# Two input tiles and the last pass: the FFN multiplies the unscaled input, the norm's scale goes on the gate

## The chip, the cores and the metric

The kernel runs on all 8 cores of one Trainium2 chip; a core works alone, on a quarter of one of the two batch rows, and no core waits for another. The metric is device time in microseconds of the slowest core. The engines of a core are named as in the profile: PE (TensorE matmul), PEld (its weight load), DVE (VectorE), ACT (ScalarE), POOL (GpSimd) and SP (SyncE); POOLq and SPq issue the transfers.

## The reference

One decoder layer over x of 2 x 8192 tokens and 1024 channels, in float32: a half-step SwiGLU FFN, a mixer, and a second half-step FFN, each between two RMSNorms.

```
def rms_norm(x, g):
    y = x * rsqrt(mean(x * x, axis=-1) + RMS_EPS)
    return y * g
def swiglu(x, w_gu, w_down):
    gate, up = split(x @ w_gu, 2)
    return (silu(gate) * up) @ w_down
x = x + 0.5 * rms_norm(swiglu(rms_norm(x, pre1), w_gu1, w_down1), post1)
y = hybrid_mixer(rms_norm(x, mix_pre), ...)      # RG-LRU groups and sliding-window attention, then @ w_o
x = x + rms_norm(y, mix_post)
x = x + 0.5 * rms_norm(swiglu(rms_norm(x, pre2), w_gu2, w_down2), post2)
```

The factor rsqrt(mean + eps) is one number per token, so `(x * s * g) @ W` is `s * ((x * g) @ W)`.

## The kernel before

**Tiles and passes.** Activations lie channel-major: a tile is 512 tokens, held as 8 chunks of 128 channels x 512 tokens. A core runs 18 FFN steps s. Steps 0 and 1 (its first two tiles) run as one interleaved pair pass, because each weight block is loaded and cast once for both; steps 2 to 17 are one pass each. Beside the FFN of pass s the kernel places, in small pieces, the mixer work of earlier tiles and the norm of tile s+1. Pass 17 is the last: it has no mixer work beside it, and its input tile is the one that the output projection of pass 16 completes.

**One FFN step.** `gu(s, j)`, for j of 0 to 21, is a turn of 16 matmuls: 8 for the gate's 128 columns (L639) and 8 for the up's (L645), each 128x128 weights against a 128x512 chunk of `hnf`, the normed input in bf16. Two pairs of PSUM banks alternate, by the turn number `gu_turn`. The gate's bank is read by ACT (tanh, L810) and by DVE ((tanh + 1) * gate, L1044); the up's bank by DVE (L1050), which writes `act`. So turn n+2 may write the gate's bank once the L1044 of turn n is through, and the up's bank once its L1050 is through. Then `down(s, m)`, m of 0 to 7, is 22 matmuls each (L669), after which ACT copies and squares the result (L819, L831) and PE adds up the squares for the post-norm (`sum_y`, L657).

**The pre-norm of a tile f** is `sq` (ACT squares of the 8 chunks of the tile, L870), `fin` (PE sums them over channels with a matmul by ones, L688; then ACT makes `rs` = exp(-0.5 ln(mean + eps)), L883 and L886), and `nr` (DVE: x times gain times rs, into `hnf`, L1129). `gu(s, 0)` waits for each chunk of `hnf`.

**The order.** `schedule()` makes one list of pieces by sorting: the base list of a pass (its gu and down) stands at whole numbers, and each other piece at the number that `PLACES` gives it. Every engine walks the same list and executes those pieces in which it has a part, strictly in that order; semaphores do the rest. A number in `PLACES` thus moves a piece on all engines at once, on PE and on the queues too. Before the pair pass stand, in fixed order, the loads, squares, `fin` and `nr` of tile 0; the pieces for tile 1 stand around `gu(0, 0)`.

**The start.** SP issues the input of tiles 0 and 1 as four loads of 1 MB (L1488). POOL casts FFN weights on their way into a ring of 5 slots (`cast_load`, L1284): the first two blocks at once, three more when tile 1's second half has landed, then the identity and the gate blocks of the recurrence (`ident`, `wgb`, L1407 and L1408). SP stores each cast block back for later passes (L1426) and, ahead of the pair pass, loads two chunks of tile 2 (L1485).

**The end of pass 16.** PE runs down(16, 6), op 0, op 1, down(16, 7), op 2 to op 7 (the output projection of the last mixer tile, `op`, 8 matmuls each, L625), `fin o` (L688), the last post-norm sum of pass 16 (`yend`), `fin f 17`, and then `gu(17, 0)`. After `fin o`, DVE's `or` scales each chunk (L1238) and adds it to the residual (L1242), which completes a chunk of tile 17; its square, its sum and its `nr` follow. `yn 16` on ACT makes the post-norm's scale of pass 16 between gu(17, 0) and gu(17, 1), and DVE's `yr 16` applies it during pass 17.

Of the kernel before, what the change touches and what calls it, by code (L numbers as in the profile page):

```python
# [13 lines left out]
D = 1024  # L14
# [27 lines left out]
        "sq f": [-18.625, -15.304, -9.911, -8.764, -7.09, -6.297, -6.058, -2.592], "fin f": [-2.59], "nr f":  # L42
        [-21.033, -2.949, -0.331, .14], "sq f 2": [-0.526, 8.665, 43.085, 44.473, 45.017, 48.313, 51.973, 52.353],
# [132 lines left out]
}  # L176

# [166 lines left out]
def side_groups(order):  # L344

    out = []
    for p in order:
        if p[0] in ("fin", "lp", "q", "gp", "op", "tr", "pv"):
            out.append(p)
        elif p == ("down", 1, 1):  # L350
            out.append(("ysum", 1))
        elif p[0] == "lg":
            out += [("gr",) + p[1:], ("gi",) + p[1:]]
        elif p[0] in ("k", "v"):
            out += [p, (p[0] + "p",) + p[1:]]
# [22 lines left out]
scan hst yc osq sqa ysa oq mx ngm esd ex ese den rec pn dn2 ob c8a c8d nsk zero""".split()  # L378
# [14 lines left out]
def emit(nc, known):  # L393
# [39 lines left out]
    with contextlib.ExitStack() as stack:  # L433
# [39 lines left out]
        oneb = sb("oneb", [128, 1], F32)  # L473
        lnhb = sb("lnhb", [128, 1], F32)
# [128 lines left out]

        def mixed(i):
# [10 lines left out]
        def tensor(pe):  # L615
# [33 lines left out]
            def sum_y(s, m):  # L649
# [7 lines left out]
                pe.matmul(y_bank(s)[:], lhsT=ones[:], rhs=sqy_of(s, m), start=(m == 0),  # L657
# [25 lines left out]
            def fin(kind, t):  # L683
                terms = norm_terms(kind, t)
# [119 lines left out]
        def scalar(ac):  # L804
            def gu(s, j):
                n = gu_turn[s, j]
                ac.wait_ge(*S["gate"][s, j])
# [4 lines left out]
            def down(s, m):  # L812
# [6 lines left out]
                ac.activation(out=y_of(s, m), in_=bank[:], func=AF.Copy)  # L819
                if s < 2:  # L820
# [12 lines left out]
            def yn(s):  # L833
                ac.wait_ge(*S["yq"][s, y_terms(s)[-1][0]])
                if s == 1:
                    b = side_bank("ysum", 1)
                    ac.activation(out=rs_o[:], in_=y_bank(1)[:], func=AF.Ln, scale=1.0 / D,
                                  bias=eps4b[:, 0:1]).then_inc(*free[b]("ysum", 1))
# [3 lines left out]
                if s:  # L842
                    ac.wait_ge(*S["ya"][s - 1 if s > 2 else 0, 7])
                ac.activation(out=rs_y[:], in_=ps[7][:], func=AF.Ln, scale=1.0 / D,
                              bias=eps4b[:, 0:1]).then_inc(*S["lny"](s))
# [3 lines left out]
            def sq(kind, t, m):  # L849
# [18 lines left out]
                if m == 6 and not alone(kind, t):  # L868
                    ac.wait_ge(*S["sqa"][kind, t, 0])
                ac.activation(out=square_of(kind, t, m), in_=src, func=AF.Square).then_inc(*S["osq"](kind, t, m))  # L870

            def fin(kind, t):
                ac.wait_ge(*S["side"]["fin", kind, t])
                b = side_bank("fin", kind, t)
                rs = rs_of(kind)
# [162 lines left out]
        def vector(ve):  # L1038
            cw = lambda c, kk: vec[:, V_CONVW + c * 4 + kk:V_CONVW + c * 4 + kk + 1]

            def gu(s, j):
                ve.wait_ge(*S["sig"][s, j])
# [51 lines left out]
            def nr(kind, t, q):  # L1094
                if q == 0:
# [560 lines left out]
```

## Time and profile before

| | |
|---|---|
| median of the 3 runs shown | 2865.61 us |
| lowest and highest of them | 2574.72 and 3043.89 us |
| span of the profiled execution, slowest core (core 5) | 2573.2 us |
| the profiled execution's own time | 2574.7 us (the run that lies 1.5 us above that span) |
| spans of the 8 cores in it | 2557.9 to 2573.2 us |
| PE busy | 2478.1 us, 96% of the span, 11810 matmuls |
| DVE, ACT, POOL busy | 1623.3, 1456.7, 208.2 us |

The page's chain of work that ended last is PE for 86% of the span: the kernel is a row of matmuls with few holes. The 40 slices show where PE is less than full: the first slice, and the last three. A time on the timeline is the microsecond of the span at which a group of instructions starts; the number behind it is how long the group lasts.

### The profile page before, as it was taken

How to read it: one execution, taken by the hardware profiler on the slowest of the kernel's cores; microseconds unless marked ns; L12 is line 12 of the kernel's file. 1: busy time of each engine (PE TensorE's matmuls, PEld its weight loads, DVE VectorE, ACT ScalarE, POOL GpSimd, SP SyncE). 2: the span in 40 equal slices, each digit the busy share in tenths (PEclk: the TensorE clock that was granted, in tenths of full speed). 3: DMA queues.
4: the chain of work that ended last, by engine and by line, in shares of the span. 5: the costliest groups of instructions: out<-in, count | busy, mean ns of one | idle time of the engine just before them, and what ended most of it. 6: DMA issues, size and time to landing. Idle time of an engine off the chain costs nothing.

```text
span 2573.2 us, 41205 instructions; the slowest of 8 cores (2557.9 to 2573.2 us)
## 1 busy us (share of the span) xinstructions
PE 2478.1 (96%) x11810; PEld 1120.4 (44%) x11810; DVE 1623.3 (63%) x2633; ACT 1456.7 (57%) x2430; POOL 208.2 (8%) x241
## 2 busy tenths in 40 slices
PE   6999999999999999999998999999999999899897
PEld 2444444444444444444443444444444444344343
DVE  4331877565656666665664877787776778577352
ACT  3112585646464737373736676685775758568421
POOL 1011000000000000000000000002232312000000
PEclk9999999999999999999999999999999999899898
DMA  9776776666767676777876767575657665475454
GB/s 212 157 157 148 164 186 176 177 175 177 189 182 194 184 195 180 194 179 216 200 218 182 204 217 197 171 219 174 203 162 240 187 201 187 138 239 160 136 166 128
DMA packets 179338, 474.17 MB, mean 184 GB/s; under 512 B 27760, under 2 KB 40176, under 8 KB 176176
## 3 DMA queue, kind: packets, MB, share of 16 engines
q1 hardware_dynamic: 138656, 356.67, 45.0%
q0 software_dynamic: 40464, 114.87, 20.4%
q8 instruction: 103, 1.69, 0.3%
q14 instruction: 115, 0.94, 0.1%
HBM read 454.72 MB, written 86.77 MB: 210 GB/s over the span
## 4 chain that ended last, share of the span: by engine, by line
PE 86%; DMA 5%; DVE 4%; issue 2%; ACT 2%; DVEq 0%; SPq 0%; ACTq 0%; POOL 0%; POOLq 0%
PE ps L639 25%; PE ps L669 24%; PE ps L645 24%; PE ps L625 9%; DMA s_X<-xs 1%; PE ps L703 1%; PE ps L688 1%; DVE s_y L1088 1%; PE ps L751 1%; PE ps L763 1%; DMA s_X<-z_save,s_table 1%; DMA s_ring<-bgu,s_table 1%; DVE s_hnm L1129 0%; DMA s_ring<-bwin 0%; DMA s_ring<-bgu 0%
## 5 line engine op out<-in xcount | busy, mean ns | idle before, releaser
L639 PE MATMUL ps<-s_hnf,s_ring 128*128 128x512 bf16 x3168 | 757.0, 381 | 20.6 <-DVE s_hnf L1129 8.1
L645 PE MATMUL ps<-s_hnf,s_ring 128*128 128x512 bf16 x3168 | 751.8, 380 | 0.0
L669 PE MATMUL ps<-s_act,s_ring 128*128 128x512 bf16 x2992 | 660.5, 379 | 0.5 <-DMA s_ring<-bd 0.5
L810 ACT ACTIVATE s_sg<-ps 128x512 f32<-128x512 f32 x396 | 235.1, 594 | 439.0 <-PE ps L639 432.8
L639 PEld LDWEIGHTS ps<-s_hnf,s_ring 128*128 128x128 bf16 x3168 | 306.8, 98 | 399.5 <-issue 43.3
L645 PEld LDWEIGHTS ps<-s_hnf,s_ring 128*128 128x128 bf16 x3168 | 310.9, 98 | 376.6 <-issue 5.7
L669 PEld LDWEIGHTS ps<-s_act,s_ring 128*128 128x128 bf16 x2992 | 291.9, 98 | 352.6 <-issue 5.6
L1044 DVE SCALAR_TENSOR_TENSOR s_sg<-s_sg,ps 128x512 f32<-128x512 f32 x396 | 271.3, 685 | 273.1 <-ACT s_sg L810 271.5
L1050 DVE TENSOR_TENSOR s_act<-ps,s_sg 128x512 bf16<-128x512 f32 x374 | 258.8, 692 | 75.9 <-PE ps L645 50.0
L870 ACT ACTIVATE s_sqn<-s_X 128x512 bf16<-128x512 f32 x248 | 150.5, 625 | 107.3 <-DVE s_X L1092 73.5
L625 PE MATMUL ps<-s_hnm,s_ring 128*128 128x512 bf16 x832 | 192.1, 379 | 4.3 <-DVE s_hnm L1129 3.4
L819 ACT ACTIVATE s_y<-ps 128x512 f32<-128x512 f32 x136 | 80.2, 590 | 120.6 <-PE ps L669 119.6
L625 PEld LDWEIGHTS ps<-s_hnm,s_ring 128*128 128x128 bf16 x832 | 80.6, 98 | 104.1 <-issue 8.5
L1129 DVE SCALAR_TENSOR_TENSOR s_hnf<-s_X,s_vec,s_rs_n 128x512 bf16<-128x512 f32 x136 | 93.7, 747 | 38.3 <-ACT s_rs_n L886 37.2
L1088 DVE SCALAR_TENSOR_TENSOR s_y<-s_y,s_gh,s_rs_y 128x512 f32<-128x512 f32 x136 | 99.9, 745 | 28.4 <-ACT s_rs_y L847 28.3
L1069 DVE TENSOR_TENSOR s_sqn<-s_sqn 128x1024 bf16<-128x1024 bf16 x100 | 68.7, 687 | 75.0 <-ACT s_sqn L870 74.7
L892 ACT ACTIVATE s_xl<-ps 128x512 f32<-128x512 f32 x64 | 37.6, 596 | 134.3 <-DVE s_xl L1136 88.4
L1144 DVE SCALAR_TENSOR_TENSOR s_xc<-s_xl,s_vec,s_xc 128x512 f32<-128x512 f32 x128 | 96.0, 750 | 11.0 <-DVE s_xc L1144 0.5
L1129 DVE SCALAR_TENSOR_TENSOR s_hnm<-s_X,s_vec,s_rs_n 128x512 bf16<-128x512 f32 x120 | 82.8, 747 | 28.3 <-ACT s_rs_n L886 28.1
L810 ACT ACT_TABLE_LOAD x68 | 87.2, 1283 | 22.7 <-PE ps L639 21.7
L625 PE MATMUL ps<-s_hnf,s_ring 128*128 128x512 bf16 x360 | 85.5, 385 | 9.3 <-DMA s_hnf<-hn_save,s_table 9.3
L1297 POOL DMA_INDIRECT s_ring<-bgu,s_table x66 | 68.6, 1039 | 272.1 <-PE ps L645 118.8
(171 smaller groups left out, 2215.0 us busy)
## 6 DMA issues: line engine op xcount, KB each, us to landing
s_ring<-bgu SPq DMA_DIRECT2D x286, 512.0 KB, 4.6
s_ring<-bd SPq DMA_DIRECT2D x208, 352.0 KB, 3.4
s_ring<-bwin SPq DMA_DIRECT2D x114, 256.0 KB, 3.6
s_X<-xs SPq DMA_DIRECT2D x80, 256.0 KB, 4.0
z_save<-s_X SPq DMA_DIRECT2D x32, 512.0 KB, 5.6
s_ring<-wgu POOLq DMA_DIRECT2D x22, 512.0 KB, 7.6
bgu<-s_ring SPq DMA_DIRECT2D x22, 512.0 KB, 5.5
bgu<-wgu POOLq DMA_DIRECT2D x22, 512.0 KB, 8.2
```

The costliest lines, as they stand in the source:

```text
L625: ins = pe.matmul(bank[:, 0:rhs.shape[2]], lhsT=slot(key)[:, kk * 128:(kk + 1) * 128], rhs=rhs[:, kk, :], start=(kk == 0), stop=(kk == 7))
L639: ins = pe.matmul(bg[:], lhsT=w[:, kk * 256:kk * 256 + 128], rhs=hnf[s % 2][:, kk, :], start=(kk == 0), stop=(kk == 7))
L645: ins = pe.matmul(bu[:], lhsT=w[:, kk * 256 + 128:kk * 256 + 256], rhs=hnf[s % 2][:, kk, :], start=(kk == 0), stop=(kk == 7))
L669: ins = pe.matmul(bank[:], lhsT=w[:, kk % HJ * 128:(kk % HJ + 1) * 128], rhs=act_of(s, kk), start=(kk == 0), stop=(kk == NJ - 1))
L810: ac.activation(out=sg[n % 2][:], in_=ps[2 * (n % 2)][:], func=AF.Tanh, scale=0.5).then_inc(*S["sig"](s, j))
L819: ac.activation(out=y_of(s, m), in_=bank[:], func=AF.Copy)
L870: ac.activation(out=square_of(kind, t, m), in_=src, func=AF.Square).then_inc(*S["osq"](kind, t, m))
L1044: ve.scalar_tensor_tensor(out=sg[n][:], in0=sg[n][:], scalar=1.0, in1=ps[2 * n][:], op0=ALU.add, op1=ALU.mult).then_inc(*S["gmul"](s, j))
L1050: ve.tensor_tensor(out=act_of(s, j), in0=ps[2 * n + 1][:], in1=sg[n][:], op=ALU.mult).then_inc(*S["act"](s, j))
L1088: ve.scalar_tensor_tensor(out=yt, in0=yt, scalar=gh[:, g + n:g + n + 1], in1=(rs_o if s == 1 else rs_y)[:], op0=ALU.mult, op1=ALU.mult).th ...
L1129: ve.scalar_tensor_tensor(out=dst, in0=src, scalar=vec[:, col + kk:col + kk + 1], in1=rs_of(kind)[:], op0=ALU.mult, op1=ALU.mult).then_inc ...
L1144: ve.scalar_tensor_tensor(out=x_c[:], in0=xl[:, c, kk:kk + NT], scalar=cw(c, kk), in1=x_c[:], op0=ALU.mult, op1=ALU.add).then_inc(*S["cv"] ...
```

## The change

The norm of tiles 0, 1 and 17 is no longer applied to the FFN's input (`LATE` = 0, 1, 17).

- `hnf` of these tiles is x times the gain only: on DVE, from the loaded input, for tiles 0 and 1; on ACT, in front of each square, for tile 17.
- `gu_open(s)` takes the place of the first turns and of `fin f`: chunk by chunk, as the chunks come, PE multiplies for turns 0 and 1 together (tile 1: turn 0 alone), and adds the squares' sum of the chunk before. In pass 17 turn 2 follows in two side banks.
- DVE multiplies the gate's result by rs into SBUF (`gmul`), ACT takes tanh of that, DVE makes (tanh + 1) * gate (`gb`) and times up (`act`): three DVE operations of a turn in place of two. The `act` of a turn is placed behind the `gmul` of the next turn.
- The missing factor on the up side cancels in the post-norm, but for its epsilon: ACT makes a term from the sum of squares (`floor_of`, an Identity between Ln and Exp), and PE adds it with one matmul more to each of the three post-norm sums.
- `PLACES`: squares of tile 1 around gu(0, 0); the first two loads and squares of tile 2 late in the pair pass; op 2 to op 7, `fin o`, `or` 0 to 6 and the squares 0 to 3 of tile 17 ahead of down(16, 7).
- POOL casts the third weight block when tile 0 has landed, and `ident` and `wgb` late in the pair pass.

The sorted list, around the two places, is: "sq 1 0 to 3, nr 1 0, nr 1 1, gu 0 0, gu 0 1, nr 1 2, sq 1 4 to 7, nr 1 3, fin 1, gu 1 0, gu 0 2, gu 1 1", behind the whole of tile 0's squares and `fin f 0`; and "down 16 6, op 0 to op 7, fin o, or 0 to 5, sq 17 0, or 6, sq 17 1 to 3, down 16 7, or 7, sq 17 4 to 7, yend 16, fin 17, gu 17 0, yn 16, gu 17 1, yr 16 0, gu 17 2, yr 16 1, gu 17 3".

```
...
+            def gu_open(s):
+                for j in opening(s):
+                    pe.wait_ge(*loaded(("gu", s, j)))
+                    if gate_before(s, j):
+                        pe.wait_ge(*gate_before(s, j))
+                        pe.wait_ge(*up_before(s, j))
+                sums = open_group("fin", "f", s)
+                terms = norm_terms("f", s)
...
+                for kk in range(8):
+                    pe.wait_ge(*(S["xg"][s, kk] if s >= 16 else S["hn"]["f", s, kk]))
+                    for j in opening(s):
+                        for n, name in enumerate(("gate", "up")):
+                            ins = pe.matmul(ps[2 * (gu_turn[s, j] % 2) + n][:],
+                                            lhsT=slot(("gu", s, j))[:, kk * 256 + n * 128:kk * 256 + n * 128 + 128],
+                                            rhs=hnf[s % 2][:, kk, :], start=(kk == 0), stop=(kk == 7))
...
+                    if kk:
+                        add(kk - 1)
+                add(7).then_inc(*S["side"]("fin", "f", s))
+                if s == 17:
+                    w = slot(("gu", s, 2))
...
             def gu(s, j):
                 n = gu_turn[s, j]
+                if s in LATE:
+                    ac.wait_ge(*S["gmul"][s, j])
+                    if s > 1 and j < 2:
+                        ac.wait_ge(*S["yq"][s - 1, y_terms(s - 1)[-1][0]])
+                    elif n >= 2:
+                        ac.wait_ge(*S["gb"][gu_at[n - 2]])
+                    ac.activation(out=tanh_of(n % 2), in_=sg[n % 2][:], func=AF.Tanh, scale=0.5).then_inc(*S["sig"](s, j))
+                    return
...
+                if kind == "f" and t in LATE and t >= 16:
...
+                    ac.activation(out=hnf[t % 2][:, m, :], in_=src, func=AF.Copy,
+                                  scale=vec[:, col:col + 1]).then_inc(*S["xg"](t, m))
                 ac.activation(out=square_of(kind, t, m), in_=src, func=AF.Square).then_inc(*S["osq"](kind, t, m))
...
+                if kind == "f" and t in LATE:
+                    ac.activation(out=rs[:], in_=ps[4 + b][:], func=AF.Ln, scale=1.0 / D,
+                                  bias=epsb[:, 0:1]).then_inc(*S["lnf"](t))
...
+                    ac.activation(out=floor_of(t), in_=ps[4 + b][:], func=AF.Identity, scale=EPS / 32,
+                                  bias=floorb[:, 0:1]).then_inc(*free[b]("fin", kind, t))
+                    ac.wait_ge(*S["lnf"][t])
+                    ac.activation(out=rs[:], in_=rs[:], func=AF.Exp, scale=-0.5).then_inc(*S["rs"](kind, t))
...
+            def late_gate(s, j):
+                ve.wait_ge(*S["gate"][s, j])
+                if j == 0:
+                    ve.wait_ge(*S["rs"]["f", s])
...
+                ve.tensor_tensor(out=sg[n][:], in0=ps[2 * n][:], in1=rs_of("f", s)[:],
+                                 op=ALU.mult).then_inc(*S["gmul"](s, j))
+
+            def late_act(s, j):
+                n = gu_turn[s, j] % 2
+                ve.wait_ge(*S["sig"][s, j])
+                ve.scalar_tensor_tensor(out=sg[n][:], in0=tanh_of(n), scalar=1.0, in1=sg[n][:],
+                                        op0=ALU.add, op1=ALU.mult).then_inc(*S["gb"](s, j))
+                ve.wait_ge(*S["up"][s, j])
...
+                ve.tensor_tensor(out=act_of(s, j), in0=bank[:], in1=sg[n][:], op=ALU.mult).then_inc(*S["act"](s, j))
...
             def gu(s, j):
+                if s in LATE:
+                    late_gate(s, j)
+                    turn_before = gu_turn[s, j] - 1
+                    if turn_before >= 0 and gu_at[turn_before][0] in LATE:
+                        late_act(*gu_at[turn_before])
...
+                        for kk in (2 * q, 2 * q + 1):
+                            ve.tensor_scalar(out=hnf[t][:, kk, :], in0=X[t][:, kk, :], scalar1=vec[:, col + kk:col + kk + 1],
+                                             scalar2=None, op0=ALU.mult).then_inc(*S["hn"](kind, t, kk))
...
             cast_load(0)
             cast_load(1)
+            po.wait_ge(*S["xld04"][0,])
+            cast_load(2)
             po.wait_ge(*S["xld14"][1,])
-            for u in range(2, NSLOT):
+            for u in range(3, NSLOT):
                 cast_load(u)
...
```

## Rows read from the trace of the kernel before

**Rows 1.** The page: busy time by engine, and PE busy in 40 slices.

```profile
PE 2478.1 (96%) x11810; PEld 1120.4 (44%) x11810; DVE 1623.3 (63%) x2633; ACT 1456.7 (57%) x2430; POOL 208.2 (8%) x241
...
PE   6999999999999999999998999999999999899897
```

**Rows 2.** Waits of PE, whole span: total us, times, longest.

```profile
PE ps L688 <- ACT s_sqn L870: 30.3, 13, 12.0
PE ps L625 <- DMA s_hnf<-hn_save,s_table: 9.3, 1, 9.3
...
PE ps L639 <- DMA s_ring<-bgu,s_table: 3.6, 1, 3.6
```

**Rows 3.** Timeline of the start: start us, length us, engine, line, operation.

```profile
18.19 1.15 ACT L870 ACTIVATE s_sqn<-s_X 128x512 bf16<-128x512 f32 x2 [4.75 <-DMA s_X<-xs]
...
21.21 0.69 ACT L883 ACTIVATE s_rs_n<-ps,s_epsb 128x512 f32<-128x512 f32 x1 [0.83 <-PE ps L688]
...
22.52 2.17 ACT L870 ACTIVATE s_sqn<-s_X 128x512 bf16<-128x512 f32 x4
...
25.98 2.11 POOL L1284 DMA_DIRECT2D s_ring<-wgu  x3 [22.75 <-DMA s_X<-xs]
...
26.30 1.10 PE L688 MATMUL ps<-s_sqn,s_ones 128*128 128x512 bf16 x2 [0.87 <-ACT s_sqn L870]
...
28.23 2.86 PE L639 MATMUL ps<-s_hnf,s_ring 128*128 128x512 bf16 x8
...
31.47 1.28 ACT L810 ACT_TABLE_LOAD   x1
...
32.76 0.60 ACT L810 ACTIVATE s_sg<-ps 128x512 f32<-128x512 f32 x1
34.09 0.68 DVE L1044 SCALAR_TENSOR_TENSOR s_sg<-s_sg,ps 128x512 f32<-128x512 f32 x1
...
34.87 0.69 DVE L1050 TENSOR_TENSOR s_act<-ps,s_sg 128x512 bf16<-128x512 f32 x1
...
36.11 1.89 PE L639 MATMUL ps<-s_hnf,s_ring 128*128 128x512 bf16 x8
...
43.02 1.89 PE L639 MATMUL ps<-s_hnf,s_ring 128*128 128x512 bf16 x8
```

**Rows 4.** Weight loads of POOL, 0 to 14 us: issue ns, first and last; landing.

```profile
L1284 POOL DMA_DIRECT2D s_ring<-wgu x2: 763/825/887, 1.6 to 2.5; - x2
...
DMA to landing us min/median/max: 11.3/12.6/13.8
```

**Rows 5.** Groups by line and shape: count, busy us, mean ns.

```profile
L819 ACT ACTIVATE s_y<-ps 128x512 f32<-128x512 f32 x136 | 80.2, 590 | 120.6 <-PE ps L669 119.6
...
L1155 DVE TENSOR_SCALAR s_xc<-s_xl,s_vec 128x512 f32<-128x512 f32 x64 | 34.7, 541 | 4.0 <-ACT s_xl L892 2.6 <-issue 1.0 <-DVE s_i_t L1170 0.4
```

**Rows 6.** Two restarts of PE: us, busy (x) by engine, PEclk, DMA share.

```profile
1388.00:1392.00 4.00, 3.87 (x10) 1.38 (x11) 0.00 (x0) 0.20 (x1) 0.00 (x0) 0.50 0.48 96
...
1841.30:1846.00 4.70, 4.61 (x14) 1.83 (x15) 0.69 (x1) 2.07 (x3) 0.00 (x0) 0.65 0.90 319
```

**Rows 7.** Timeline of the end of pass 16 and the start of pass 17.

```profile
2402.70 4.91 PE L669 MATMUL ps<-s_act,s_ring 128*128 128x512 bf16 x22
...
2407.88 10.52 PE L625 MATMUL ps<-s_hnm,s_ring 128*128 128x512 bf16 x48
...
2419.54 0.59 PE L688 MATMUL ps<-s_hnp,s_ones 128*128 128x512 bf16 x2
...
2421.93 1.41 DVE L1238 SCALAR_TENSOR_TENSOR s_ycat<-s_ycat,s_vec,s_rs_o 128x512 f32<-128x512 f32 x2 [24.39 <-ACT s_rs_o L886]
...
2430.85 1.29 DVE L1242 TENSOR_TENSOR s_X<-s_X,s_ycat 128x512 f32<-128x512 f32 x2
...
2436.50 5.22 PE L639 MATMUL ps<-s_hnf,s_ring 128*128 128x512 bf16 x8 [2.91 <-DVE s_hnf L1129]
...
2444.18 1.89 PE L639 MATMUL ps<-s_hnf,s_ring 128*128 128x512 bf16 x8
```

More of the change, by code:

```diff
@@ L176, with opening @@
 }
+LATE = (0, 1, 17)
+def opening(s):
+    return (0,) if s == 1 else (0, 1)
 def cast_chunks():
@@ L357, in side_groups @@
             out += [p + (pair,) for pair in range(2)]
+        elif p == ("gu", 17, 0):
+            out += [("gate", 17, 2), ("up", 17, 2)]
     return out
@@ L602, in used, with hnf_readers @@
             return S["side"][key]
+        def hnf_readers(t):
+            out = [S["up"][t - 2, NJ - 1]]
+            for i in range(NMIX):
+                if t == att_pass(i) + 1:
+                    out += [S["side"][group] for group in (("q", i, 3), ("kp", i), ("vp", i), ("gp", i, 3))]
+            return out
         def mixed(i):
@@ L627, in project, with add @@
                 return ins
+            def gu_open(s):
[6 more added lines that the diff above has]
+                terms = norm_terms("f", s)
+                def add(n):
+                    pe.wait_ge(*terms[n][1])
+                    return pe.matmul(sums[:], lhsT=ones[:], rhs=terms[n][0], start=(n == 0), stop=(n == 7))
+                for kk in range(8):
[5 more added lines that the diff above has]
+                                            rhs=hnf[s % 2][:, kk, :], start=(kk == 0), stop=(kk == 7))
+                            if kk == 7:
+                                ins.then_inc(*S[name](s, j))
+                    if kk:
[3 more added lines that the diff above has]
+                    w = slot(("gu", s, 2))
+                    pe.wait_ge(*loaded(("gu", s, 2)))
+                    for n, name in enumerate(("gate", "up")):
+                        bank = open_group(name, s, 2)
+                        for kk in range(8):
+                            ins = pe.matmul(bank[:], lhsT=w[:, kk * 256 + n * 128:kk * 256 + n * 128 + 128],
+                                            rhs=hnf[s % 2][:, kk, :], start=(kk == 0), stop=(kk == 7))
+                        ins.then_inc(*S[name](s, 2))
             def gu(s, j):
+                if s in LATE and j == 0:
+                    gu_open(s)
+                if s in LATE and (j in opening(s) or (s, j) == (17, 2)):
+                    return
                 w = slot(("gu", s, j))
@@ L656, in sum_y @@
                     pe.wait_ge(*S["lno"][s - M0])
-                pe.matmul(y_bank(s)[:], lhsT=ones[:], rhs=sqy_of(s, m), start=(m == 0),
+                if m == 0 and s in LATE:
+                    pe.wait_ge(*freed("fin", "f", s))
+                    pe.matmul(y_bank(s)[:], lhsT=ones[:], rhs=floor_of(s), start=True, stop=False)
+                pe.matmul(y_bank(s)[:], lhsT=ones[:], rhs=sqy_of(s, m), start=(m == 0 and s not in LATE),
                           stop=(m == y_terms(s)[-1][0])).then_inc(*S["yq"](s, m))
@@ L819, in down @@
                 ac.activation(out=y_of(s, m), in_=bank[:], func=AF.Copy)
+                if m == 0 and s in LATE:
+                    for t in ((0, 1) if s < 2 else (s,)):
+                        ac.wait_ge(*S["gb"][t, NJ - 1])
                 if s < 2:
@@ L836, in yn @@
                     b = side_bank("ysum", 1)
-                    ac.activation(out=rs_o[:], in_=y_bank(1)[:], func=AF.Ln, scale=1.0 / D,
-                                  bias=eps4b[:, 0:1]).then_inc(*free[b]("ysum", 1))
+                    ac.wait_ge(*S["gmul"][1, NJ - 1])
+                    ac.activation(out=rs_o[:], in_=y_bank(1)[:], func=AF.Ln, scale=1.0 / D).then_inc(*free[b]("ysum", 1))
                     ac.wait_ge(*freed("ysum", 1))
@@ L1309, in cast @@
                 group, name, index, col, cols = CASTS[s][n]
+                if (s, n) == (0, 0):
+                    po.dma_start(out=ident[:], in_=ident_d[:, :]).then_inc(*S["c_idn"]("ident"))
+                    po.dma_start(out=wgb[:].rearrange("p a b -> p (a b)"), in_=wg_d[:, :]).then_inc(*S["c_wg"]("wgb"))
                 kind, t, at = pace[s, n]
```

63 lines of the change are left out of this document (50 added, 13 removed), and 10 rows, old and new, of the table PLACES.

## The prediction

> **What bounds the kernel now.** I read the page's busy times first: PE works 2478.1 of 2573.2 us, and its 40 slices are full but for the first and the last three [rows 1]. 11810 matmuls at the 0.216 us that a full-speed turn shows (32 from 36.11 to 43.02 [rows 3]) are 2551 us at most, so everything that can be won lies in holes. The waits of PE come next: the largest by far is the sum of squares waiting for ACT's squares, 30.3 us in 13 waits; the next, 9.3 us for a gathered tile, is in a pass that is not touched, as is one of 3.6 [rows 2]. The timelines then show the two places where the change works. At the start PE has its first turn at 28.23, and after it a turn every 3.45 us: four turns are done at 43.02 [rows 3]. At the end, between `fin o` (over at 2420.1) and the second turn of pass 17 at 2444.18 [rows 7], PE does some 25 matmuls in 24 us. What the change is worth is decided in these two stretches; in between all engines walk the same pieces, shifted together.
>
> The profiled execution has its own time of 2574.7 us, against which the sum is made; the median of the three runs, 2865.61, is 291 us above it. No term below scales with the total, so I forecast for an execution like the profiled one.
>
> **The start, step by step.** PE's first work is now `gu_open(0)`. It needs both first weight blocks: the second is issued at 2.48 and lands 13.8 later, at 16.3 [rows 4]. The input is no limit (tile 0's second half lands at 18.19 [rows 3], PE then is in its second chunk). It is 40 matmuls (32 and the 8 of the sum, which are moved, not new). PE starts at half clock, 1.2 GHz, 0.43 us a matmul; after its dense start at 26.30 it was at full speed some 4 us later, since the eight from 28.23 took 2.86 [rows 3], and after a hole of 9.3 us ten matmuls took 4.0 us at a granted clock of 0.50 [rows 2, 6]. So 9.3 matmuls in 4.0 us and 30.7 at 0.216: the sum of tile 0 is ready at 26.9.
>
> Now tile 1's first turn waits for `act(0, 0)`, and that only starts here. On ACT: 0.11 to wake, Ln 0.77 (21.21 to 21.98 [rows 3]), the new Identity, Exp 0.63. Identity is not in the trace: I take 0.65, between a Copy of a PSUM bank, 0.59 [rows 5], and Ln with its bias column, 0.69 [rows 3]; the upper end adds a table load ahead of it and of Exp, 2 x 1.28. rs is there at 29.1. Next in ACT's order stand four squares of tile 1, 2.17 [rows 3], then the table load for tanh, 1.28, and tanh, 0.6 (31.47, 32.76 [rows 3]): 33.2. DVE's gmul is long done; `gb` and `act` take 0.78 + 0.69 (34.09 to 34.87 and on [rows 3]) and two wake-ups of 0.1: 34.9. PE has stood from 26.9 to 35.0. Before, it began the same turn at 36.11 [rows 3], so 1.1 us is left of a start that is 11.9 us earlier.
>
> After the hole PE is at half clock again. `gu_open(1)` is 24 matmuls, 8 of them its sum, which before was done ahead of 28.23: 4.0 + 14.7 x 0.216 = 7.2, to 42.2. The gate of turn (0, 2) runs on to 43.9. Its up needs `act(0, 1)`, and DVE has that behind `gmul(1, 0)`, which waits for tile 1's rs: 0.11, a table load back to Ln, 1.28, then 0.77, 0.65, 0.63, and on DVE 0.2 + 0.69 for gmul, 0.78 + 0.79 for gb and act: 48.1. This second hole of 4.2 us costs some speed too: after the one of 3.6 us PE did 14 matmuls in 4.61 us, where full speed makes 21, so 1.6 us [rows 2, 6]. Four turns are done at 48.1 + 1.73 + 1.6 = 51.4 instead of 43.02: **8.4 us lost**. From there PE needs the act of two turns ago 3.45 us after the gate that releases it, and DVE's gmul, gb and act end 2.3 us after: 1.1 us of slack.
>
> What is moved around this is hidden. `nr` on tile 0 and 1 becomes a multiplication by one column, at 0.54 [rows 5]; all sixteen end, even at the 0.69 of an operation with two inputs, while PE is held by weights or by act. POOL's third block, issued at 18.2 rather than 25.98 [rows 3], lies against tile 1's second half, whose chunks are wanted only at about 38; the two tile 2 loads that leave SP's queue, and `ident` and `wgb` that leave POOL's, make room, and nothing needs them before the next passes. If that cover is gone, a late half tile costs the difference, at most the 7.8 us that lie between the landings of the two second halves (18.19, 25.98 [rows 3]). The three matmuls for the epsilon are new: **0.6 us lost**.
>
> **The end, step by step.** Down(16, 7), 4.75 us of PE, leaves the middle of the op's (2402.70 to 2407.88 with two sums [rows 7]) and goes behind `fin o`. So op 2 to `fin o` and the chain behind them come 5.2 earlier: DVE starts `or` at 2416.7 instead of 2421.93, has the first chunk of tile 17 at 2418.8 and one more each 1.27 us, the last at 2426.9 (before 2432.1) [rows 7]. Its weights are loaded five uses ahead in the new order, as before. PE runs down(16, 7) from 2414.9 to 2419.7. But its result is copied and squared on ACT, and there squares 0 to 3, each with the new scaled copy, stand ahead. A pair costs 1.25, as long as a chunk on DVE (the copy between 0.59 and 0.69, as Identity, and the square 0.54), so ACT is at it only at 2423.9, through at 2425.0, and PE's last sum of pass 16, ahead of `gu_open(17)`, waits from 2419.7. After 5.3 us PE is at half clock. 40 matmuls: 4.0 + 6.6, done at 2435.9; the chunks come in time (the last at 2428.9).
>
> From the sum: rs 2.2 later, gmul 0 and 1, table load, tanh 0 at 5.1 after the sum. Then ACT has `yn 16`: table load, Ln, Exp (to 7.7), and a table load again for tanh 1 (to 9.6). Before, PE had nothing to wait for there: a turn's act came straight behind its tanh. On DVE, `yr 16 0` stands ahead of the second act and takes 2.1 from 7.9; then gmul 2, gb 1, act 1: 12.2 after the sum. PE meanwhile does turn 2 in its side banks (3.45) and the gate of turn 3 (to 5.6); the up of turn 3 waits for act 1 for 6.6 us, and runs from 12.2, with 1.9 us of half clock: four turns done 15.8 after the sum, at 2451.7. Before: 2444.18 + 3 x 3.45 = 2454.5. **2.8 us won.** So of the 24 us that looked free, most becomes a wait for tanh and for act.
>
> **Sum:** 8.4 + 0.6 - 2.8 = 6.2 us more, 2574.7 + 6.2 = **2581 us**, 0.2% up.
>
> **A rule against it.** The row shows a table load of 1.28 and tanh starting 1.29 after its start [rows 3]; the sum goes by that. The Trainium skill, ScalarE: Activation LUTs (What ACT_TABLE_LOAD costs), counts a drain of some 1.38 with it, 2.66 in all, and asks to batch functions by set. By its figure the five loads on the path would add 6.9 and the sum would be 2588, an estimate from that page; the trace does not agree, since no 1.38 stands between load and tanh.
>
> **The rivals.**
>
> *The holes are covered* (0.14). If act(0, 0) came before PE is through with the opening, the next two turns would follow it: 26.9 + 5.2 + 3.45 = 35.5, 7.5 us won; without the wait for act 1, four turns of pass 17 would end at 2442.8, 11.7 won: 2556. For it: the change does start PE 11.9 us earlier. Against: the chain of 8 us from the sum to act, whose every link has a row. One of the two covered (0.12): 2565 (start, 15.9 better) or 2572 (end, 8.9 better).
>
> *A table load holds ACT for twice its row* (0.08). Five loads lie on the path (tanh and Ln at the start; tanh, Ln, tanh at the end), 1.28 more each: 6.4, 2587. Against it are the 1.28 that stand between two operations. The rule of the Trainium skill named above is this case.
>
> *DVE becomes the bound in the 66 changed turns* (0.04), the side slower by over 2%. Three operations in a turn are 0.69 + 0.78 + 0.69 against 3.45 of PE; it decides when they pass 3.45. To cost another 46 us each turn must be 0.7 longer, thus DVE 4.15 a turn, nearly twice the rows: 2627.
>
> *The third block delays tile 1* (0.04): up to 7.8 us, 2589. The forecast has 0.58.
>
> **The numbers.** Bounds of the unknowns: Identity with loads, three times on a path, adds 7.9; half clock for 6.9 us instead of 4.0 after each of four restarts (after 2436.50 PE needed until 2444.18 for 16 matmuls [rows 7], the longest) 1.4 each, 5.6; downward, restarts at half the price give 3 and the scaled copy at 0.59 half a microsecond. The forecast's own range is 2573 to 2594. To hold 8 in 10 I take half of the covered cases and the longer loads: 2562 to 2597. 2%, about what a measurement can tell from no change, is 51 us: more than all holes at both ends together, so faster has 0.02, slower 0.05 (the DVE case and a little for a wait not seen), no change 0.93.
>
> **What would show it.** Right: PE's first L639-like matmuls near 16.3; a hole from about 27 to 35 that ends with DVE's act, not with a transfer; a second of some 4 us ending with act(0, 1); four turns done near 51; at the end PE waiting for ACT's square of down(16, 7) to about 2425 plus the shift, and a hole of 6 to 7 us before the up of turn 3, behind `yr 16 0`. Wrong: PE's turns of the pair pass more than 3.45 us apart (DVE), the first hole ended by a landing, or no hole behind the opening.

## The result, and the profile after

The changed kernel took 2702.47 us, the median of 10 runs (2581.6 to 2959.79); the kernel before, beside it, 2577.57 (10 runs). Six of the ten runs, with a mean granted clock of 0.84 to 0.95 on the cores of one die and 2699 us or more, are left out of the ratio, as such runs of the kernel before are. The other four took 2581.6, 2586.81, 2587.01 and 2593.22, and the ratio after to before is **1.0046, interval 1.0033 to 1.0059**: slower by 11.8 us (8.5 to 15.2), a small loss that the measurement resolves.

Where it went is read by cutting each core's span at four events that every version has: the first `down` matmul of the pair pass, of pass 2, of pass 16 and of pass 17. Means over the 8 cores of one profiled execution, worked out from the traces; all versions but the first two are experiments of the next section:

```
us, mean of 8 cores    to pair pass's  to pass 2's  to pass 16's  to pass 17's  to the   span
                       first down      first down   first down    first down    end
before                 181.6           177.0        1997.0        154.4         56.5     2566.5
after                  190.9           179.4        1996.4        152.2         56.7     2575.7
start_only             191.1           180.0        1997.1        154.1         56.6     2578.9
end_only               181.8           177.0        1997.8        152.2         56.6     2565.6
start_act_early        187.6           179.0        1996.1        152.4         56.7     2571.8
start_warm             186.8           179.6        1997.9        152.7         56.7     2573.6
end_copy_first         182.3           176.9        1994.4        146.3         56.6     2556.5
end_yr_later           181.8           177.5        1997.9        147.5         56.7     2561.4
end_both               182.1           177.2        1996.6        143.0         56.6     2555.5
end_both_warm          182.1           177.3        1997.7        141.3         56.6     2555.0
all_four               186.3           179.7        1995.2        143.2         56.7     2561.2
```

The start (first column) lost 9.3 us, the stretch from there to the first `down` of pass 2 (second) lost 2.4, and the end (fourth) won 2.2. The third column scatters by core, from 1989.8 to 2004.5 before and 1989.1 to 2004.7 after, so its -0.6 is no finding. First and fourth repeat within 0.7 between versions that share their code there, and the experiments are read by these two. The second is 176.9 to 177.5 in the six versions with the start of before and 179.0 to 180.0 in the five with the changed one. The mean span is 9.2 us longer, which lies in the interval of the ratio, where only the slowest core counts.

The page of the changed kernel (slowest core, 7, span 2585.3): busy time by engine, and PE in 40 slices. Beside [rows 1], PE has the same work and three matmuls more; its first slice is lower, and an 8 among the last four has become a 9.

```profile
PE 2480.6 (96%) x11813; PEld 1123.3 (43%) x11813; DVE 1653.0 (64%) x2692; ACT 1466.7 (57%) x2443; POOL 207.8 (8%) x241
...
PE   5999999999999999999998999999899999899997
```

The waits of PE (total, times, longest) in the first 70 us of the changed kernel:

```profile
PE ps L671 <- DMA s_ring<-wgu: 17.7, 1, 17.7
PE ps L671 <- DVE s_act L1166: 7.7, 1, 7.7
PE ps L709 <- DVE s_act L1166: 3.8, 1, 3.8
```

and from 2398 to 2480 us:

```profile
PE ps L709 <- DVE s_act L1166: 6.4, 1, 6.4
PE ps L724 <- ACT s_sqy L911: 4.9, 1, 4.9
PE ps L671 <- issue: 0.4, 1, 0.4
```

L671 is `gu_open`, L709 the up half of a turn, L724 the post-norm's sum; L1166 is the new `act`. Four holes, none of which a transfer ends once the first weights are there. The pre-norm sum's waits for ACT's squares, which led [rows 2], are gone from both stretches, and waits for `act` and for the square of down(16, 7) stand in their place. The timeline shows each chain. The start (start us, length us, engine, line, operation):

```profile
17.69 3.57 PE L671 MATMUL ps<-s_hnf,s_ring 128*128 128x512 bf16 x8 [17.69 <-DMA s_ring<-wgu]
...
28.70 0.59 PE L665 MATMUL ps<-s_hnp,s_ones 128*128 128x512 bf16 x2
29.39 0.69 ACT L974 ACTIVATE s_rs_n<-ps,s_epsb 128x512 f32<-128x512 f32 x1 [8.15 <-PE ps L665]
29.98 0.68 ACT L978 ACTIVATE s_xcb<-ps,s_floorb 128x512 bf16<-128x512 f32 x1
30.55 0.63 ACT L981 ACTIVATE s_rs_n<-s_rs_n 128x512 f32<-128x512 f32 x1
31.07 2.18 ACT L960 ACTIVATE s_sqn<-s_X 128x512 bf16<-128x512 f32 x4
...
33.26 1.28 ACT L882 ACT_TABLE_LOAD   x1
34.56 1.15 ACT L882 ACTIVATE s_sqy<-s_sg 128x512 f32<-128x512 f32 x2
35.29 0.69 DVE L1159 SCALAR_TENSOR_TENSOR s_sg<-s_sqy,s_sg 128x512 f32<-128x512 f32 x1 [2.73 <-ACT s_sqy L882]
...
36.09 0.69 DVE L1166 TENSOR_TENSOR s_act<-ps,s_sg 128x512 bf16<-128x512 f32 x1
...
37.03 1.87 PE L671 MATMUL ps<-s_hnf,s_ring 128*128 128x512 bf16 x4 [7.74 <-DVE s_act L1166]
...
43.90 1.89 PE L703 MATMUL ps<-s_hnf,s_ring 128*128 128x512 bf16 x8
44.14 1.28 ACT L974 ACT_TABLE_LOAD   x1 [6.36 <-PE ps L665]
...
48.78 0.69 DVE L1166 TENSOR_TENSOR s_act<-ps,s_sg 128x512 bf16<-128x512 f32 x1
...
49.62 2.53 PE L709 MATMUL ps<-s_hnf,s_ring 128*128 128x512 bf16 x8 [3.83 <-DVE s_act L1166]
...
51.95 2.97 PE L703 MATMUL ps<-s_hnf,s_ring 128*128 128x512 bf16 x8
...
54.76 1.89 PE L709 MATMUL ps<-s_hnf,s_ring 128*128 128x512 bf16 x8
```

PE begins its first turn 10.9 us earlier than on the same core before (28.58 there), stands from 29.3 to 37.0 while the chain from Ln to `act` runs, with four squares of the next tile in the middle of it, and stands again for `act` of turn (0, 1). The eighth half turn ends and the ninth begins at 51.95, but slowly; the tenth, at 54.76, is the first at full speed. A ninth at full speed (1.73) would have begun at 53.0, and this time, with the slow stretch counted in, is set against the 43.46 at which the ninth began on the same core before ([rows 3] show it for another core at 43.02).

The end, the same view:

```profile
2428.76 4.91 PE L736 MATMUL ps<-s_act,s_ring 128*128 128x512 bf16 x22
...
2433.11 0.72 ACT L958 ACTIVATE s_hnf<-s_X,s_vec 128x512 bf16<-128x512 f32 x1 [2.62 <-DVE s_X L1387]
...
2437.77 0.58 ACT L896 ACTIVATE s_y<-ps 128x512 f32<-128x512 f32 x1
...
2438.98 0.59 PE L724 MATMUL ps<-s_sqy,s_ones 128*128 128x512 bf16 x1 [4.88 <-ACT s_sqy L911]
...
2450.30 3.62 PE L685 MATMUL ps<-s_hnf,s_ring 128*128 128x512 bf16 x16
...
2455.33 1.28 ACT L927 ACT_TABLE_LOAD   x1
...
2458.05 1.28 ACT L882 ACT_TABLE_LOAD   x1
2458.13 1.41 DVE L1225 SCALAR_TENSOR_TENSOR s_y<-s_y,s_gh,s_rs_y 128x512 f32<-128x512 f32 x2 [1.22 <-ACT s_rs_y L930]
...
2462.29 3.57 PE L709 MATMUL ps<-s_hnf,s_ring 128*128 128x512 bf16 x8 [6.40 <-DVE s_act L1166]
...
2465.65 2.73 PE L703 MATMUL ps<-s_hnf,s_ring 128*128 128x512 bf16 x8
...
2468.22 1.89 PE L709 MATMUL ps<-s_hnf,s_ring 128*128 128x512 bf16 x8
```

Down(16, 7) (L736) is through at 2433.5, but ACT copies it (L896) only at 2437.77, behind four pairs of scaled copy and square; the sum waits 4.88. Then the two tables that `yn 16` swaps (2455.33 and 2458.05), and `yr 16` on DVE, stand ahead of the `act` that PE waits 6.40 for. Behind each hole PE is slow: these rows of the windows view of the same core give, in us, from and to, length, and busy time by engine; then the granted clock (0.50 is 1.2 GHz, half of 2.4), DMA share and GB/s.

```profile
37.00:40.40 3.40, 3.37 (x8) 1.17 (x9) 1.36 (x4) 0.79 (x2) 0.00 (x0) 0.50 1.00 193
...
2462.30:2468.20 5.90, 5.90 (x16) 2.16 (x17) 2.99 (x5) 0.63 (x1) 0.00 (x0) 0.57 0.22 67
```

The 2.4 us of the second column lie at the seam where the pair pass gives way to pass 2. There PE does the last post-norm sum of the pair pass (L657 before, L724 after) and then the gate of turn (2, 0) (L639, L703). The kernel before, core 5, timeline and windows view:

```profile
260.87 0.38 PE L657 MATMUL ps<-s_sqy,s_ones 128*128 128x512 bf16 x1 [1.64 <-DVE s_sqy L1061]
261.24 1.89 PE L639 MATMUL ps<-s_hnf,s_ring 128*128 128x512 bf16 x8
...
261.00:264.40 3.40, 3.40 (x16) 1.55 (x16) 2.81 (x5) 2.84 (x4) 0.00 (x0) 1.00 1.02 154
```

The changed kernel, core 7:

```profile
271.67 0.38 PE L724 MATMUL ps<-s_sqy,s_ones 128*128 128x512 bf16 x1 [1.99 <-DVE s_sqy L1198]
272.01 3.05 PE L703 MATMUL ps<-s_hnf,s_ring 128*128 128x512 bf16 x8
...
272.60:276.00 3.40, 3.40 (x10) 1.22 (x8) 3.40 (x7) 1.63 (x3) 0.00 (x0) 0.50 0.88 128
```

The sum waits 1.99 us for DVE's addition of squares where it waited 1.64, and behind it PE runs 3.4 us at a granted clock of 0.50, which costs 1.7; before, the clock stayed at 1.00. This is so on all eight cores of both kernels. Two of the three new matmuls lie in the same stretch and take 0.4. In `start_warm`, an experiment of the next section, the clock stays at 1.00 there on cores 1 and 2, and the stretch takes 178.3 and 177.1, against 179.6 to 180.8 on the other six. Why the wait grew, and why the clock falls behind it, no run shows.

### The profile page after: what moved, and what is told of

Read it like the earlier page. It is cut to its first block, busy times and chain, and to the rows that moved or that the text cites. A ratio compares the mean times of both kernels' runs of the same rounds, so it can differ in the third digit from the quotient of the medians.

```text
span 2585.3 us, 41432 instructions; the slowest of 8 cores (2566.0 to 2585.3 us)
## 1 busy us (share of the span) xinstructions
PE 2480.6 (96%) x11813; PEld 1123.3 (43%) x11813; DVE 1653.0 (64%) x2692; ACT 1466.7 (57%) x2443; POOL 207.8 (8%) x241
## 4 chain that ended last, share of the span: by engine, by line
PE 87%; DMA 4%; DVE 4%; issue 3%; ACT 2%; DVEq 0%; ACTq 0%; SPq 0%; POOL 0%; POOLq 0%
PE ps L736 25%; PE ps L703 24%; PE ps L709 24%; PE ps L650 9%; PE ps L772 1%; PE ps L671 1%; DMA s_X<-xs,s_table 1%; PE ps L757 1%; DVE s_y L1225 1%; PE ps L820 1%; DMA s_ring<-wgu 1%; PE ps L832 1%; DMA s_ring<-bwin 1%; DVE s_sg L1181 0%; PE ps L724 0%
## 5 line engine op out<-in xcount | busy, mean ns | idle before, releaser
L703 PE MATMUL ps<-s_hnf,s_ring 128*128 128x512 bf16 x3120 | 746.5, 382 | 21.6 <-DMA s_ring<-bgu,s_table 7.1
L709 PE MATMUL ps<-s_hnf,s_ring 128*128 128x512 bf16 x3120 | 742.2, 381 | 10.2 <-DVE s_act L1166 10.2
L736 PE MATMUL ps<-s_act,s_ring 128*128 128x512 bf16 x2992 | 661.1, 379 | 0.0
L703 PEld LDWEIGHTS ps<-s_hnf,s_ring 128*128 128x128 bf16 x3120 | 302.9, 98 | 395.3 <-issue 45.8
L709 PEld LDWEIGHTS ps<-s_hnf,s_ring 128*128 128x128 bf16 x3120 | 306.5, 98 | 382.7 <-issue 18.6
L736 PEld LDWEIGHTS ps<-s_act,s_ring 128*128 128x128 bf16 x2992 | 292.1, 98 | 352.9 <-issue 5.3
L887 ACT ACTIVATE s_sg<-ps 128x512 f32<-128x512 f32 x330 | 195.7, 593 | 271.2 <-PE ps L703 263.2
L1181 DVE SCALAR_TENSOR_TENSOR s_sg<-s_sg,ps 128x512 f32<-128x512 f32 x330 | 225.7, 684 | 179.2 <-ACT s_sg L887 177.5
L1187 DVE TENSOR_TENSOR s_act<-ps,s_sg 128x512 bf16<-128x512 f32 x330 | 228.2, 691 | 61.0 <-PE ps L709 36.2
L896 ACT ACTIVATE s_y<-ps 128x512 f32<-128x512 f32 x136 | 80.2, 590 | 118.7 <-PE ps L736 116.4
L882 ACT ACTIVATE s_sqy<-s_sg 128x512 f32<-128x512 f32 x66 | 41.5, 630 | 170.4 <-DVE s_sg L1153 169.5
L650 PE MATMUL ps<-s_hnf,s_ring 128*128 128x512 bf16 x360 | 85.5, 385 | 7.6 <-DMA s_hnf<-hn_save,s_table 7.6
L1321 DVE TENSOR_TENSOR s_i_t<-s_i_t,s_m_t 128x512 f32<-128x512 f32 x64 | 44.0, 688 | 73.9 <-ACT s_m_t L1031 72.4
```

The lines of the kernel that those rows point to most:

```text
L650: ins = pe.matmul(bank[:, 0:rhs.shape[2]], lhsT=slot(key)[:, kk * 128:(kk + 1) * 128], rhs=rhs[:, kk, :], start=(kk == 0), stop=(kk == 7))
L703: ins = pe.matmul(bg[:], lhsT=w[:, kk * 256:kk * 256 + 128], rhs=hnf[s % 2][:, kk, :], start=(kk == 0), stop=(kk == 7))
L709: ins = pe.matmul(bu[:], lhsT=w[:, kk * 256 + 128:kk * 256 + 256], rhs=hnf[s % 2][:, kk, :], start=(kk == 0), stop=(kk == 7))
L736: ins = pe.matmul(bank[:], lhsT=w[:, kk % HJ * 128:(kk % HJ + 1) * 128], rhs=act_of(s, kk), start=(kk == 0), stop=(kk == NJ - 1))
L887: ac.activation(out=sg[n % 2][:], in_=ps[2 * (n % 2)][:], func=AF.Tanh, scale=0.5).then_inc(*S["sig"](s, j))
L1181: ve.scalar_tensor_tensor(out=sg[n][:], in0=sg[n][:], scalar=1.0, in1=ps[2 * n][:], op0=ALU.add, op1=ALU.mult).then_inc(*S["gmul"](s, j))
```

## The experiments

The edits are shown shortened; a line with # stands for those that it names.

**One half of the change each.** `start_only` keeps tiles 0 and 1 as changed and puts the last pass back:

```diff
-LATE = (0, 1, 17)
+LATE = (0, 1)
     # PLACES[16]: op, fin o, or and sq f at their numbers of before
-    elif p == ("gu", 17, 0):
+    elif p == ("gu", 17, 0) and 17 in LATE:
```

> Only tiles 0 and 1 are changed; the end of pass 16 and pass 17 are as before the change. Theory (the loss is PE waiting for act(0, 0) and act(0, 1), and the half clock behind these holes): PE holes of 7.7 and 3.8 us at the start as in the changed kernel, first down of the pair pass 9.3 us later than before, nothing at the end: 9.5 us more than before, ratio 1.0037. Rival (the end loses too, or the moved transfers cost in the middle): with the end undone the loss falls to 5 us or less, ratio below 1.002.

`end_only` keeps the last pass as changed and puts the start back:

```diff
-LATE = (0, 1, 17)
+LATE = (17,)
     # PLACES[0], POOL's first loads, and the post-norm of tile 1 as before
```

> Only the last pass is changed, with the projections moved; the start is as before the change. Theory: holes of 4.9 us ahead of the last post-norm sum of pass 16 and of 6.4 us ahead of the up of turn 3 of pass 17, and still 2 us won from the first down of pass 16 to the first down of pass 17: ratio 0.9992. Rival (the end is where the change loses): ratio above 1.001.

Measured: start_only 2589.8 us median, ratio 1.0037 (1.0005 to 1.0069), with its loss in the start (191.1) and in the rest of the pair pass (180.0), and the end as before (154.1). That the ratio meets the expected 1.0037 is luck: the expectation had nothing for the pair pass, and the mean span is 12.4 longer. end_only 2575.16, ratio 0.9986 (0.9959 to 1.0013), with the start as before (181.8) and the end as changed (152.2). At start and end the two parts add up: +9.5 and -2.2 against +9.3 and -2.2 for both. The change loses by its first two tiles alone, and its half at the end is a small gain that the whole time cannot show.

**The two holes of the end**, on top of `end_only`. `end_copy_first` moves the squares 0 to 3 of tile 17, and with them their scaled copies, behind down(16, 7) in the list:

```diff
-  "sq f": [28.91, 28.92, 28.93, 28.94, 30.632, ...
+  "sq f": [30.6, 30.605, 30.61, 30.615, 30.632, ...
```

> As end_only, with the squares 0 to 3 of tile 17 behind the copy of down(16, 7) on ACT. Theory (ACT's order holds PE): the hole of 4.9 us ahead of the last sum becomes about 1, that of 6.4 stays; 5 to 6 us less than 152.2. Rival (the chunks of tile 17 at 1.27 us hold the opening): 2 us less at most, with PE waiting for chunks in the opening.

`end_yr_later` moves `yn 16` and the first two `yr 16` some turns into pass 17:

```diff
-  "yr": [1.8, 2.152, 10.599, ...    "yn": [.738]
+  "yr": [5.8, 7.2, 10.599, ...      "yn": [4.738]
```

> As end_only, with yn 16 behind turn 4 and the first two yr 16 behind turns 5 and 7 of pass 17. Theory: the hole of 6.4 us ahead of the up of turn 3 becomes 3.4, that of 4.9 ahead of the last sum stays; from the first down of pass 16 to that of pass 17 3 to 4 us less than 152.2. Rival (the chain from the sum to tanh holds it): hole still over 5 us.

`end_both` does the two together:

> As end_only, and two pieces moved: yn 16 behind turn 4 and the first two yr 16 behind turns 5 and 7 of pass 17; the squares 0 to 3 of tile 17 behind the copy of down(16, 7) on ACT. Theory (act(17, 1) waits for two table loads and a residual update, and the last sum for ACT's order): the hole of 6.4 us shrinks to about 3.2, that of 4.9 to about 1.3, and with the half clock saved 8.5 us less than end_only: ratio 0.996, faster than the kernel before. Rival (the pass is held by DVE's chunks of 1.27 us and by its third operation, whatever stands ahead): at most 3 us less than end_only, and turns of pass 17 longer than 3.45 us.

Measured: end_copy_first (one run, 2566.2) has the end at 146.3, 5.9 less, and its wait for ACT's square is 0.9 where it was 4.9. end_yr_later (one run, 2572.41) has it at 147.5, 4.7 less, and 3.4 left of the hole of 6.4. That is more than the 3.0 of the hole, because behind what is left of it five of the eight cores go on at full speed, as core 7 does here (windows view, columns as before); the other three lose 1.7:

```profile
2443.05:2448.05 5.00, 5.00 (x24) 2.27 (x25) 3.15 (x5) 1.00 (x2) 0.00 (x0) 1.00 0.33 105
```

end_both took 2563.36 (12 runs), ratio **0.9949 (0.9936 to 0.9961)**: faster than both kernels, with the end at 143.0. The two moves won 5.9 and 4.7 alone and 9.2 together, since with both all eight cores lose 1.4 to 2.9 behind the hole of 3.4 that is left. The waits of PE in end_both from 2400 to 2480 us:

```profile
PE ps L709 <- DVE s_act L1164: 3.4, 1, 3.4
PE ps L724 <- ACT s_sqy L911: 1.0, 1, 1.0
PE ps L671 <- ACT s_hnf L958: 0.6, 1, 0.6
```

What went of both holes was order and not arithmetic: every operation is still there. What is left is the chain rs, gmul, table load, tanh, `gb`, `act`, 3.4 us longer than the work PE has meanwhile. On DVE the gmul of turn 2 still stands in it, ahead of the second `gb`; no run moved that.

**The two holes of the start.** `start_act_early`, on top of the changed kernel, takes the `act` of turn (0, 1) out from behind `gmul` of turn (1, 0):

```diff
     late_gate(s, j)
-    if turn_before >= 0 and gu_at[turn_before][0] in LATE:
+    if turn_before >= 0 and gu_at[turn_before][0] in LATE and (s, j) != (1, 0):
         late_act(*gu_at[turn_before])
+    if (s, j) == (0, 1):
+        late_act(0, 1)
```

> The changed kernel with one move: act(0, 1) ahead of gmul(1, 0) on DVE. Theory (the second hole is DVE's order): the first hole stays at 7.7 us, the one of 3.8 gives way to two of 0.7 and 1.8 (before the gate and the up of turn (1, 1)), too short for the half clock; the first down of the pair pass comes 2.5 to 3.3 us earlier than in the changed kernel (190.9 us, mean over the cores). Rival (the second hole is tile 1's rs with its table load, whatever the order): the first down no more than 1 us earlier.

`all_four` does this and the two moves of the end, and also lets the squares 0 to 3 of tile 1 follow `gu(0, 1)`, so that tanh no longer stands behind them:

```diff
-  "sq f": [-0.5, -0.45, -0.4, -0.35, 1.21, ...
+  "sq f": [1.02, 1.04, 1.06, 1.08, 1.21, ...
```

> The changed kernel with the two moves of end_both and two at the start: the squares 0 to 3 of tile 1 behind the tanh of turns (0, 0) and (0, 1) on ACT, and act(0, 1) ahead of gmul(1, 0) on DVE. Theory: the first hole shrinks from 7.7 to 5.5 us, the second from 3.8 to 2.7 in all; the start loses about 4.5 instead of 9.3, the end wins 10.5: 6 us less than before, ratio 0.9977, but slower than end_both. Rival (the first hole is set by tile 1 or the weights landing): first hole unchanged at 7.7, ratio 0.999 or more.

Measured: start_act_early (one run, 2580.76) has the start at 187.6, 3.3 less; the hole of 3.8 became 1.8 and 0.7. all_four took 2572.6 (12 runs), ratio 0.9972 (0.9944 to 1.0), start 186.3 and end 143.2. It gains less than end_both, and its interval ends at 1.0: the start of the change, mended so far, still loses 4.7, and the rest of the pair pass 2.7. Its first hole was expected to shrink by the squares' 2.2 and shrank from 7.7 to 6.5 only. Its timeline says why:

```profile
30.09 0.63 ACT L981 ACTIVATE s_rs_n<-s_rs_n 128x512 f32<-128x512 f32 x1
...
31.59 1.28 ACT L882 ACT_TABLE_LOAD   x1 [0.87 <-DVE s_sg L1153]
32.88 1.15 ACT L882 ACTIVATE s_sqy<-s_sg 128x512 f32<-128x512 f32 x2
...
35.36 1.86 PE L671 MATMUL ps<-s_hnf,s_ring 128*128 128x512 bf16 x4 [6.53 <-DVE s_act L1166]
```

With the squares gone ACT stands idle for 0.87 us, and the table load begins when DVE's gmul is through, not before: it stands behind the wait of its tanh. So the squares had hidden gmul, and only what went beyond it could be won.

**What the clock costs behind the holes of the start.** `start_warm` leaves both holes and fills them with 32 and 16 matmuls whose result nobody reads; no part of the computation is left out.

```diff
+  def fill(count):
+      for n in range(count):
+          pe.matmul(ps[7][:], lhsT=ones[:], rhs=hnf[0][:, n % 8, :], start=True, stop=True)
   def gu_open(s):
+      if s == 1:
+          fill(32)
...
+      if (s, j) == (0, 2):
+          fill(16)
       if up_before(s, j):
```

> The changed kernel with 32 matmuls that nobody reads in the first hole of the start and 16 in the second, 6.9 and 3.5 us of PE at full speed, in a bank that is free there. Theory (each hole costs its length and a stretch at half clock behind it): the waits end when they did, and PE goes on at full speed: first down of the pair pass some 3.7 us earlier than in the changed kernel, near 187.2. Rival (the holes cost their length alone, or the extra matmuls push the waits out): 190.9 or later.

Measured (one run, 2579.42): the start is 186.8, 4.1 less. The fills and what follows them on the timeline (L656 is the fill, L677 `gu_open`, L717 the up half):

```profile
28.69 7.07 PE L656 MATMUL ps<-s_hnf,s_ones 128*128 128x512 bf16 x32
36.60 1.02 PE L677 MATMUL ps<-s_hnf,s_ring 128*128 128x512 bf16 x4 [0.84 <-DVE s_act L1174]
...
43.50 3.62 PE L656 MATMUL ps<-s_hnf,s_ones 128*128 128x512 bf16 x16
47.51 1.89 PE L717 MATMUL ps<-s_hnf,s_ring 128*128 128x512 bf16 x8 [0.39 <-DVE s_act L1174]
```

The first hole is no shorter (28.69 to 36.60 is 7.9, with the fill in it), but the four matmuls behind it take 1.02 where they took 1.87. Of the 9.3 lost at the start some 4 is thus half clock, about 2 for each hole (in the changed kernel PE loses 1.4 to 2.9 us behind each, from core to core, means 2.0 and 2.1), and the rest is the holes' length, less what starting earlier gave.

**The same for the hole left in `end_both`:** 14 unread matmuls ahead of the up of turn (17, 3). They write the bank of tile 17's sum of squares, which has been read by then (the expectation names the gate's).

```diff
+  if (s, j) == (17, 3):
+      pe.wait_ge(*S["rs"]["f", 17])
+      for n in range(14):
+          pe.matmul(ps[4 + side_bank("fin", "f", 17)][:], lhsT=ones[:], rhs=hnf[1][:, n % 8, :],
+                    start=True, stop=True)
```

> This is end_both (the old first two tiles; the last pass by chunks, with the row sums earlier and the two additions of the norm's chain later) with 14 matmuls whose result nobody reads put into the hole of 3.4 us ahead of the up projection of turn (17,3); they write the bank of that turn's gate after it has been read, and no part of the computation is left out. Theory: the hole ends when it ended before, with the activation of turn (17,2), so its length is not won; but TensorE goes on at full speed behind it, where in end_both it restarts at half clock. Some 1 to 2 us of the stretch of the last pass go: 143.0 to about 141.5, ratio to the kernel before about 0.9943. Rival: nothing is lost behind so short a hole, and the stretch stays at 143.0, or the extra matmuls run past the end of the hole and it grows to 144 or more.

Measured: 2561.95 us (6 runs), ratio **0.9940 (0.9926 to 0.9954)**; the end is 141.3, 1.7 less than end_both. In end_both the granted clock of the 5.0 us behind the hole is 0.68, here 1.00; the window of end_both (core 7), columns as above:

```profile
2437.70:2442.70 5.00, 4.94 (x16) 1.98 (x17) 1.98 (x3) 0.63 (x1) 0.00 (x0) 0.68 0.10 23
```

The same 5.0 us of end_both_warm (core 4):

```profile
2441.50:2446.50 5.00, 5.00 (x24) 2.29 (x25) 3.15 (x5) 1.02 (x2) 0.00 (x0) 1.00 0.36 108
```

The up of turn (17, 3) starts 8.95 us after the first matmul of turn 2 in both (2428.81 to 2437.76; 2432.54 to 2441.49), so the hole itself did not change. Whether end_both_warm is faster than end_both in time cannot be said, since their intervals overlap; that its last pass is shorter, the columns show. Both beat the kernel before and the changed one.

## Why the prediction was right or wrong

**The frame failed.** "No term below scales with the total, so I forecast for an execution like the profiled one": the four runs of the ratio have a median of 2586.9, 5.9 above the forecast and inside its range, but the median of all ten, 2702.47, is 105 above the end of the range, 2597. The forecast had no term and no chance for that, although it set out from a median 291 above its profiled execution. No run here links this part to the change.

**In the sum, the term for the three new matmuls failed, and the bound on what can be told.** The text took 2% as about what a measurement tells from no change; the interval of the ratio is 0.26% wide, so a loss of 0.46% is told from none. The sum said +6.2; the ratio says +11.8 (8.5 to 15.2), the mean span +9.2. The lower end of the forecast's own range does not come out of its terms either: 3 and half a microsecond below 2581 are 2577.5, not 2573. Term by term:

- *The three matmuls, 0.6 forecast, 2.4 measured for the two in the pair pass.* The matmuls themselves take 0.4, near what was counted. The text put everything else between the start and pass 16 at nothing; the sum at the end of the pair pass waits 0.35 longer, and 1.7 us of half clock follow it.
- *Start, -8.4 forecast, -9.3 measured.* On core 7 four turns are done at 53.0 where I had 51.4; the mean of the cores is 52.8, against 43.5 before. The second weight block is there at 17.69 and not 16.3. The cores begin between 16.6 and 18.0, a spread that the landings of a single core in [rows 4] could not show; before, too, the block landed at 16.3 to 17.6 on cores 4 to 7. The opening lasts 11.6 instead of 10.6, since PE's matmuls follow each other at 0.43 us for 5.8 us after its start (17.69 to 23.5) and not for 4.0; on the other cores this lasts 2.9 to 5.9. Everything behind was within 0.4 on core 7: the first hole 7.7 against 8.1, the opening of tile 1 6.9 against 7.2, the second hole 3.8 against 4.2, half clock behind it 1.7 against 1.6.
- *End, 2.8 forecast, 2.2 measured.* The wait for the copy of down(16, 7) is 4.9 against 5.3, the opening 10.4 against 10.6, the hole ahead of the up of turn 3 6.4 against 6.6, four turns 16.2 after the sum, the half clock counted in, against 15.8.
- *Identity* takes 0.68, at the upper end of 0.59 to 0.69, with no table load of its own.

**The mechanism held at the two places that the text worked through**: the holes are where they were put, they are ended by the operations named, and moving a link (`gmul` ahead of `act`, the copies of tile 17, `yn` and `yr`) took out that part of the hole. The four squares gave 1.2 of their 2.2 only. One link I had not seen, since it was covered: gmul, not only the squares, stands ahead of tanh's table load. And the seam to pass 2, a third place, was not looked at.

**The rivals.** The holes are not covered; it took the moves of the experiments to cover part of them. That end_both's end is 11.4 below the kernel before (154.4 to 143.0), where the rival had 11.7, is luck: the rival took away the wait for `act` alone, and end_both most of the other hole and half of this one. A table load takes 1.28, and its function starts 1.30 after it began (33.26 to 34.56), so the 2.66 of the Trainium skill (ScalarE: Activation LUTs, What ACT_TABLE_LOAD costs) does not stand in this trace, and that rival falls. DVE is not the bound: behind the second hole PE's half turns follow each other at 1.73, as before. The third block delayed nothing that PE waits for: tile 1's second half came some 1.7 later (the loads of POOL that wait for it start at 28.1 against 26.3, means of the cores), and both holes of the start end with `act`.

## What to carry to other kernels

Starting the busiest engine earlier was worth nothing here by itself. Write out the chain of dependent operations that its next step waits for, in the new order and on each helper engine, and look in it for work that is only queued there: moving that (a copy, an addition, a square) turned a gain of 2 us into 11 at the end.

A wait of the matmul engine was often paid a second time in what follows it at half clock: 1.7 to 2.5 us, means over the cores, behind holes of 2.0 to 7.7. Read the granted clock behind every wait that a change makes longer, also behind a short one that stood there before: 0.35 us more came with 1.7 us of it here. Where a hole could not be closed, matmuls that nobody reads gave that part back.

A term of "nothing" for a long stretch wants a check of its own, and so does the choice of the execution that a forecast is made for.

## What the runs showed of the hardware that was not expected

What follows a wait of PE is not settled by its length alone. Behind the hole of 3.36 us in front of the up of turn (17, 3) all eight cores of end_both lose 1.4 to 2.9 us to half clock; behind the same hole in end_yr_later three cores lose 1.7 and five at most 0.2. Behind 7.7, 6.4, 4.9 and 3.8 us all cores lose (means 2.0, 2.5, 1.8 and 2.1), and behind 1.99 at the seam to pass 2 as well (1.7), except two cores of start_warm; behind 1.8 and 0.7 in start_act_early and 1.64 in the kernel before none does. The Trainium skill (TensorE: Matmul & The Clock Gate, HAM oscillation — how this bites in real kernels) tells of a kernel whose matmul engine waits again and again and pays for a slow restart each time. The windows agree for most holes, 0.50, 0.57 and 0.68 behind them and 1.00 behind the one that was filled, but not for the five cores of end_yr_later.

A table load of ACT waited with the function it is for: it began 0.87 us after ACT was free in all_four, right behind gmul, though nothing but tanh's input was missing. And DVE's multiplication of a float32 chunk by one column into bf16 took 0.49 us in the mean, and four of them, overlapping, 1.67 to 1.77, where [rows 5], by which it was counted, have 0.54 for one.
